# Layer norms of a hybrid backbone step: the context piece moves from VectorE to GpSimd, half of the third piece from ScalarE to VectorE

## The chip, the cores and the metric

One core of one Trainium2 chip. The metric is the device time of one execution in microseconds. The engines are TensorE (PE, with its weight loads as PEld), VectorE (DVE), ScalarE (ACT), GpSimd (POOL) and SyncE (SP), which issues most of the DMAs. Each engine runs its own program in order; semaphores tie them together.

## The reference, cut to what matters

Two layers act on 128 context tokens and 512 latent tokens of width 1024. Each layer mixes tokens and then runs a feed-forward part, and after each of the two stands

```python
x = layer_norm(alpha * x + gate * y, ln_g, ln_b)   # mean and variance over the 1024 features
h = x * (1 + scale) + shift                        # per group: context or latent
```

where `y` is the output of the mixer or of the feed-forward part and `h` is what the next part multiplies with its weights. The kernel keeps x transposed, features on the partitions (8 blocks of 128, `KT`) and the 640 tokens (`NT`) along the free axis.

## The kernel before, in words

**Three norms of this form** are in the kernel: norm 1 (layer 0 after its mixer, ahead of the first FFN product), norm 2 (layer 0 after its FFN, ahead of the next layer's input projection) and norm 3 (layer 1 after its mixer, ahead of the router of the experts). The last norm of all has other code.

**Pieces.** `PIECES` (L648) cuts the 640 tokens into four column pieces: 0 (128 latent tokens), 1 and 2 (192 latent tokens each) and 3, the 128 context tokens. As all 8 feature blocks are handled at once, an elementwise operation on a piece has 128x1024 or 128x1536 elements. PE forms the mean of every token, spread over all partitions, by products with a constant matrix (`average`, L2918) into one PSUM bank. Then for each piece:

- DVE subtracts the mean (L1782 to L1783, `centred`). The last of the four frees the mean's bank.
- ACT squares the piece into a work buffer `z` (`square`, L1469), PE averages the squares (`variance`, L2927), and ACT makes 1/sqrt(var + eps) of it in two passes, Ln and Exp (`root`; `rstd_ready`).
- DVE multiplies the piece by it (`scale`, L1765; `scaled`).
- The modulation z = x * gain + shift has one instruction per feature block. DVE does four blocks of pieces 0 and 1 and all eight of piece 3; ACT does the other four of pieces 0 and 1 and all eight of piece 2 (`modulated`, L1770 on DVE).
- ACT rounds z to f16 as the upper half (`upper_of`; `hi_ready`), DVE subtracts that from z for the lower half (`lower`, L1777; `h_ready`).
- PE multiplies the piece with its weights as soon as `h_ready` counts it (`by_pieces`, L2352): 48 matmuls for two blocks of outputs, in the order of the pieces. In norm 3 PE runs the router on the pieces instead.

After the pieces DVE runs `residual` (L1797): eight instructions (four in norm 3, the other four amid the routing) that apply the norm's gain to x for the next residual sum.

**Order of the work.** Nothing is planned: each engine's program is written out by hand, and an instruction waits at the head of its engine's queue until its semaphore counts far enough. `L.do` issues an instruction and waits until it has ended, `L.need(s)` waits for one more signal of `s`, `L.full(job)` for a PSUM job of PE, `L.done(job)` until its bank is free again.

**Weights and POOL.** A weight block comes by DMA into one of three slots of `wbuf`. ACT scales it and makes its upper half in f16 (`w_hi`), POOL subtracts that for the lower half (`lower`, L827, and in the FFN loop L1000; `w_lo`). PE waits for `w_lo` before it uses a block, L2959 in the FFN's slab loop and through `split_piece` (L2335, L2419) in the projection; SP waits for it before it loads the next block into the slot (L733, and `freed`). In POOL's program the last lowerings of a layer's mixer (L986) are followed by the FFN's slab loop, which begins with the three lowerings of the first slab; after the slab loop the next layer begins with the lowerings of qa0 and qa1. In layer 1 POOL has nothing more to do until the routing has given each token its slots.

Most helpers record their line, so the profile shows DVE's tensor_tensor as L1687, its tensor_scalar as L1691 and PE's matmuls as L2328.

Of the kernel before, what the change touches and what calls it, by code (L numbers as in the profile page):

```python
# [15 lines left out]
ALU = mybir.AluOpType  # L16
ACT = mybir.ActivationFunctionType
# [5 lines left out]
P = 128  # L23
D = 1024
KT = D // P
# [263 lines left out]
def backbone_kernel(nc, x_prompt, x_sample, cache_k, cache_v, state_gdn, state_hgrn, c, c_ctx, w_mod, b_mod, w_in,  # L289
# [12 lines left out]
    with ctx:  # L302
        where = [(nc.sbuf_base + 31) // 32 * 32]

        def sb(name, shape):
            t = nc.alloc_sbuf_tensor_at(name, shape, F32, offset=where[0])
            ADDR[name] = where[0]
            where[0] += (int(np.prod(shape[1:])) * 4 + 31) // 32 * 32
            return t

        def over(name, shape, at, dt=F32):
            return nc.alloc_sbuf_tensor_at(name, shape, dt, offset=at)
# [8 lines left out]
        xT = sb("xT", [P, KT, NT])  # L321
# [33 lines left out]
        mrstd = over("mrstd", [P, NT], SPARE)  # L355
# [36 lines left out]
        def cst(name, *shape):  # L392
            o, w = CONST_AT[name]
            return mem(const, o, *(shape + (w // int(np.prod(shape)),)))
# [16 lines left out]
        mean = cst("mean").broadcast_to([P, P])  # L411
# [14 lines left out]
        rstd = mem(mix, NE * NT + 4 * NT, NT)  # L426
        nbuf = [mem(mix, 0, KT, NT), mem(mix, 8192, KT, NT)]
# [37 lines left out]
        def mixed(i, k):  # L465
# [54 lines left out]
            "f_in f_ln lf_ready l2_sq l2_r l2_ready ab_in ab_exp la_ready "  # L520
            "eg_ready dm_in dm_exp kg_ready egl_ready kd_ready qg_ready cs_ready t_ready t_turned lt_ready "
            "hg_ready lp_hi lp_lo kk_exp kk_ready kw_ready qb_ready qe_ready ke_ready ac_ready ah_ready o_zero o_sq oc_ready oc_sq rs_ready o_ready "
            "near_in wide_ready ltc_ready tt_ready t5_act t6_act ah_clear centred sq_ready rstd_ready scaled xn_ready v_in v_exp "
            "hot_ready m_hot g2_out zero_in id_ready x1_first x1_out picked_ready slots_ready tiles_ready gates_ready xs_out "
            "m_hi13 m_lo13 m_hi2 m_lo2 m_xt m_xhi m_xlo m_up m_silu m_act m_ahi m_alo m_turn m_at "
            "m_down m_yact m_ydve row_in xr_in dg_ready y_psum y_mul lnv_ready lnr_ready lnb_ready").split()}
# [87 lines left out]
        def heads_of(state, f):  # L614

            return state.rearrange("d (r f) k v -> f k (d r) v", f=2)[f]

        def head(S, f):
            return S[f * HD:(f + 1) * HD]
# [28 lines left out]
        PIECES = ((0, slice(0, 128)), (0, slice(128, 320)), (0, slice(320, LAT)), (1, slice(LAT, NT)))  # L648
# [174 lines left out]
        def _(pool):  # L823
            L = Lane(pool, "pool_chain")
            g = nc.gpsimd
# [8 lines left out]
            def send(l, S, dst):  # L834

                for f in range(2):
                    pool.dma_start(heads_of(dst[0, l], f), head(S, f)).then_inc(sg["out_done"], 16)

            for l in range(DEPTH):
# [28 lines left out]
                for x, (n, t) in enumerate(units):  # L868
                    L.done(f"{l}.O{n}_{t}")
                    c = slice(n * P, (n + 1) * P)  # L870
# [115 lines left out]
                for what in OUT_PIECES:  # L986
                    lower(l, what)
                    if what == "wo1":
                        L.done(f"{l}.hs4")
                        send(l, SH, new_sh)  # L990
                if l % 2:
                    continue
                base, sbase = PS_BASE[l], SPLIT_BASE[l]
# [12 lines left out]
                    slab(s)  # L1006
                L.made["w_lo"] = sbase + 3 * SLABS[l]
                L.took["w_hi"] = sbase + 3 * SLABS[l]

            pool.wait_ge(sg["slots_ready"], 1)  # L1010
            pool.wait_ge(sg["zero_in"], 16 * MT)
# [12 lines left out]
            for s in range(MS + 3):  # L1024
                if s >= 6 and s % MQ == 2:
                    j = (s - 6) // MQ
# [7 lines left out]
                if s % MQ == 0 and 2 <= s // MQ + 2 < MT:  # L1034
                    j = s // MQ
# [11 lines left out]
        def _(act):  # L1047
            L = Lane(act, "act_chain")
            a = nc.scalar
# [49 lines left out]
            s = L.full("par")  # L1099
# [11 lines left out]
            for l in range(DEPTH):  # L1111
                J = lambda name: f"{l}.{name}"
# [17 lines left out]
                for h in range(2):  # L1130
                    for part, t0, t1 in (("a", 0, 4), ("b", 4, 5)):
                        j = J(f"f{h}{part}")
                        s = L.full(j)[:, 0:(t1 - t0) * 256].rearrange("p (t n) -> p t n", n=256)
# [3 lines left out]
                for t in range(6):  # L1137
                    s = L.full(J(f"b{t}"))
# [10 lines left out]
                for part, t0, t1 in (("a", 0, 4), ("b", 4, 5)):  # L1149
                    j = J(f"i{part}")  # L1150
# [63 lines left out]
                for x, (n, t) in enumerate(units):  # L1214
                    w = window(n)[2]
                    j = J(f"T{n}_{t}")
# [211 lines left out]
                s = L.full(J("rsL"))  # L1428
# [16 lines left out]
                def norm(i):  # L1445

                    z, r = nbuf[l % 2], mrstd[:, :] if l % 2 else rstd
                    at, _ = norm_of(l, i)

                    def root(v):  # L1450

                        j, c = J(f"var{i}{'abcd'[v]}"), PIECES[v][1]
                        L.free(a.activation(r[:, c], L.full(j)[:, 0:c.stop - c.start], ACT.Ln, bias=eps[:, 0:1]), j)
                        L.do(a.activation(r[:, c], r[:, c], ACT.Exp, scale=-0.5), "rstd_ready")

                    def modulated(v, ks):

                        g_, c = PIECES[v]
                        L.need("scaled")
                        for k in ks:  # L1460
                            L.do(a.activation(z[:, k, c], xT[:, k, c], ACT.Identity, scale=lnm[at][:, 0, k, g_:g_ + 1],  # L1461
                                              bias=lnm[at][:, 1, k, g_:g_ + 1]))

                    def upper_of(v):

                        c = PIECES[v][1]
                        L.do(a.activation(h2[0][:, :, c], z[:, :, c], ACT.Copy), "hi_ready")

                    def square(v):  # L1469

                        c = PIECES[v][1]
                        L.done(J(f"mean{i}")) if v == 3 else L.need("centred")
                        L.do(a.activation(z[:, :, c], xT[:, :, c], ACT.Square), "sq_ready")

                    square(0)
                    square(1)
                    root(0)
                    square(2)
                    root(1)
                    modulated(0, range(4, KT))  # L1480
                    L.need("scaled")
                    upper_of(0)
                    square(3)
                    root(2)
                    modulated(1, range(4, KT))
                    root(3)
                    L.need("scaled")
                    upper_of(1)
                    modulated(2, range(KT))
                    upper_of(2)  # L1490
                    L.need("scaled")
                    upper_of(3)
# [91 lines left out]
            for s in range(MS + 3):  # L1584
                if s >= 6 and s % MQ == 2:
                    j = (s - 6) // MQ
# [95 lines left out]
        def _(dve):  # L1682
            L = Lane(dve, "dve_chain")
            v_ = nc.vector

            def tt(o, x, y, op, to=None, job=None):
                ins = v_.tensor_tensor(o, x, y, op)  # L1687
                L.free(ins, job) if job else L.do(ins, to)
# [66 lines left out]
            def norm(l, i):  # L1755

                n, _ = norm_of(l, i)
                z, r = nbuf[l % 2], mrstd[:, :] if l % 2 else rstd
                j = f"{l}.mean{i}"
                s = L.full(j)  # L1760

                def wide(v, c):
                    return v[:, c].unsqueeze(1).broadcast_to([P, KT, c.stop - c.start])

                def scale(v):  # L1765
                    c = PIECES[v][1]
                    L.need("rstd_ready")
                    tt(xT[:, :, c], xT[:, :, c], wide(r, c), ALU.mult, to="scaled" if v < 3 else None)

                def modulated(v):  # L1770
                    g, c = PIECES[v]
                    n_k = KT if v == 3 else 4
                    for k in range(n_k):
                        ts(z[:, k, c], xT[:, k, c], lnm[n][:, 0, k, g:g + 1], ALU.mult, lnm[n][:, 1, k, g:g + 1], ALU.add,
                           to="scaled" if k == n_k - 1 else None)

                def lower(v):  # L1777
                    c = PIECES[v][1]
                    L.need("hi_ready")
                    tt(h2[1][:, :, c], z[:, :, c], h2[0][:, :, c], ALU.subtract, to="h_ready")  # L1780

                for v, (_, c) in enumerate(PIECES):  # L1782
                    tt(xT[:, :, c], xT[:, :, c], wide(s, c), ALU.subtract, to="centred", job=j if v == 3 else None)  # L1783
                scale(0)
                modulated(0)
                scale(1)
                lower(0)
                modulated(1)
                scale(2)
                scale(3)  # L1790
                lower(1)
                modulated(3)
                lower(2)
                lower(3)
                residual(l, i, range(4 if l % 2 else KT))

# [31 lines left out]
            for l in range(DEPTH):  # L1828
                J = lambda name: f"{l}.{name}"
# [29 lines left out]
                for t in range(6):  # L1859
# [9 lines left out]
                    for w in range(CONV):  # L1869
# [3 lines left out]
                        else:  # L1873
                            stt(cv[:, t, :], pad[:, t, w:w + CVW], par[:, at:at + 1], cv[:, t, :], ALU.mult, ALU.add,
                                to="conv_done" if (t, w) == (5, CONV - 1) else None)
# [18 lines left out]
                for t in range(5):  # L1894
                    s = L.full(J(f"rot{t}"))
# [85 lines left out]
                wide = lambda j: L.full(J(j)).rearrange("p (m i) -> p m i", m=8)  # L1981
# [103 lines left out]
                for i in range(7):  # L2085
# [19 lines left out]
                    if s_:  # L2105
                        n, j = i - 2, J(f"gs{i - 2}")
# [32 lines left out]
                for u in range(UNITS):  # L2139
# [16 lines left out]
                    j = J(f"A{u}")  # L2156
                    s = L.full(j).rearrange("p (f i) -> p f i", f=2)[:, :, 0:192]
# [18 lines left out]
                for m in range(KT):  # L2176
                    s = L.full(J(f"wo{m}"))
                    for g, a0, a1 in groups:
                        stt(xT[:, m, a0:a1], s[:, a0:a1], modT[:, l, 16 + m, g:g + 1], xT[:, m, a0:a1], ALU.mult, ALU.add,
                            job=J(f"wo{m}") if g else None)  # L2180
# [73 lines left out]
            for s in range(MS + 3):  # L2254
                if s >= 6 and s % MQ == 2:
                    j = (s - 6) // MQ
# [904 lines left out]
```

## Time and profile before

| | us |
|---|---|
| median of 3 runs | 2382.66 |
| lowest, highest run | 2378.59, 2385.62 |
| span of the profiled execution, first to last instruction | 2378.1 |
| PE busy in the span | 2118.8 (89%) |
| DVE busy | 1449.5 (61%) |
| ACT busy | 1283.3 (54%) |
| POOL busy | 754.2 (32%) |

The page of the profile gives no other time of the profiled execution than its span, which is 0.5 below the fastest run and 4.6 below the median. Busy shares are averages over stages with different limits. The rows below are of the stages of the norms: norm 1 from 659 to 692, norm 2 from 1129 to 1163, norm 3 from 1703 to 1734 us after the start of the span.

### The profile page before, as it was taken

The numbers are of one execution on the slowest core, as the hardware profiler recorded it, in microseconds if no ns is written. First come the engines' busy times: TensorE is split into PE (matmuls) and PEld (weight loads), VectorE is DVE, ScalarE is ACT, GpSimd is POOL, SyncE is SP. The second block draws the span as 40 slices with busy tenths as digits, with TensorE's granted clock in tenths as the row PEclk, the third lists the DMA queues.
The fourth block names the chain that finished last, engine by engine and source line by source line (L and its number), as shares of the span: only waits on it lengthen the run. The fifth ranks groups of instructions, "written<-read, shape, count | busy, mean of one in ns | idle before, by whom it ended". The sixth has DMA issues, their size and how long they took to land.

```text
span 2378.1 us, 54636 instructions
## 1 busy us (share of the span) xinstructions
PE 2118.8 (89%) x23130; PEld 1305.1 (55%) x23130; DVE 1449.5 (61%) x1797; ACT 1283.3 (54%) x1665; POOL 754.2 (32%) x556
## 2 busy tenths in 40 slices
PE   5999787978989999999899878878869999999994
PEld 3756456745565555555675558645544444444442
DVE  3254656668261221215558667595379999999985
ACT  3443554556453333423543665465368877778763
POOL 0332115433404242423233236422023333333332
PEclk8999898988999999999999989998979999999997
DMA  9352680020303131315231000100456777990014
GB/s 285 121 174 77 212 285 28 4 58 8 106 17 106 53 106 53 106 53 166 77 103 39 1 10 4 41 21 22 140 223 223 238 265 276 330 335 34 36 65 183
DMA packets 215529, 278.48 MB, mean 117 GB/s; under 512 B 28321, under 2 KB 188941, under 8 KB 215183
## 3 DMA queue, kind: packets, MB, share of 16 engines
q1 hardware_dynamic: 203776, 243.60, 31.5%
q0 software_dynamic: 8432, 29.89, 3.4%
q8 instruction: 166, 2.72, 0.5%
q10 hardware_dynamic: 3103, 1.85, 0.3%
q14 instruction: 52, 0.43, 0.1%
HBM read 368.36 MB, written 29.11 MB: 167 GB/s over the span
## 4 chain that ended last, share of the span: by engine, by line
PE 53%; issue 16%; DVE 13%; POOL 8%; ACT 7%; DMA 2%; SPq 1%; POOLq 0%; DVEq 0%; ACTq 0%
PE ps L2328 50%; POOL mix L1000 6%; DVE mix L1695 1%; DVE arena L1687 1%; DVE mix L1687 1%; DMA wbuf<-in_w_mod 1%; POOL mix L1003 1%; DVE small L1910 1%; DVE arena L1691 1%; SPq L727 1%; DVE mix L1849 1%; DMA const<-in_w_mod 1%; ACT mix L1461 1%; PE ps L3097 1%; PE ps L3073 1%
## 5 line engine op out<-in xcount | busy, mean ns | idle before, releaser
L2328 PE MATMUL ps<-hT,mix 128*128 128x512 f16 (+2 forms) x3024 | 376.7, 287 | 25.0 <-DVE hT L1687 11.8
L2328 PE MATMUL ps<-w,xgT 128*128 128x512 f16 x1632 | 366.3, 381 | 5.3 <-DVE w L2228 5.3
L2228 DVE SCALAR_TENSOR_TENSOR w<-wst,w 128x2048 f16<-128x2048 f32 x136 | 309.8, 2318 | 25.6 <-ACT w L1558 25.5
L2328 PEld LDWEIGHTS ps<-hT,mix 128*128 128x128 f16 x3024 | 227.1, 99 | 172.9 <-issue 22.2
L1032 POOL TENSOR_TENSOR a<-aval,a 128x256 f16<-128x256 f32 x68 | 158.3, 2328 | 370.4 <-ACT a L1606 370.4
L2328 PEld LDWEIGHTS ps<-w,xgT 128*128 128x128 f16 x1632 | 157.7, 98 | 184.5 <-issue 9.6
L1558 ACT ACTIVATE w<-wst 128x2048 f16<-128x2048 f32 x136 | 251.5, 1898 | 9.6 <-DMA xs_rows<-htok,slot_i 9.6
L2328 PE MATMUL ps<-mix 128*128 128x512 f16 (+5 forms) x1856 | 204.7, 288 | 15.7 <-POOL mix L1003 8.8
L2328 PE MATMUL ps<-hT,arena 128*128 128x128 f16 (+1 forms) x1440 | 200.7, 300 | 1.1 <-DVE const L1687 1.1
L2328 PE MATMUL ps<-w2m,aT 128*128 128x512 f16 x816 | 187.2, 379 | 3.8 <-DVE aT L2266 3.8
L2328 PEld LDWEIGHTS ps<-mix 128*128 128x128 f16 (+3 forms) x1856 | 121.3, 123 | 90.4 <-POOL mix L1003 12.4
L2234 DVE SCALAR_TENSOR_TENSOR w2m<-wst,w2m 128x2048 f16<-128x2048 f32 x68 | 155.7, 2290 | 15.0 <-ACT w2m L1566 14.6
L2192 DVE SCALAR_TENSOR_TENSOR mix<-ps,mix 128x640 f32<-128x640 f32 x22 | 18.1, 825 | 238.6 <-PE ps L2328 238.6
L831 POOL TENSOR_TENSOR arena<-wbuf,arena 128x2048 f16<-128x2048 f32 x24 | 99.8, 4157 | 195.7 <-ACT arena L1063 195.6
L2328 PEld LDWEIGHTS ps<-hT,arena 128*128 128x128 f16 x1440 | 111.3, 98 | 88.0 <-issue 5.8
L1000 POOL TENSOR_TENSOR mix<-wbuf,mix 128x2048 f16<-128x2048 f32 x33 | 134.4, 4089 | 57.0 <-ACT mix L1510 56.8
L2328 PEld LDWEIGHTS ps<-w2m,aT 128*128 128x128 f16 x816 | 79.6, 98 | 100.2 <-DVE aT L2266 4.7
L1566 ACT ACTIVATE w2m<-wst 128x2048 f16<-128x2048 f32 x68 | 129.4, 1902 | 0.2 <-PE ps L2328 0.2
L2328 PE MATMUL ps<-arena 64*32 64x32 f32 (+5 forms) x4320 | 104.7, 219 | 22.0 <-issue 18.4
L1003 POOL TENSOR_TENSOR mix<-mix 128x640 f16<-128x640 f32 x22 | 30.7, 1396 | 256.8 <-ACT mix L1519 256.8
L2199 DVE TENSOR_TENSOR arena<-arena,ps 128x640 f32<-128x640 f32 x80 | 65.6, 821 | 73.7 <-PE ps L2328 73.7
L2328 PEld LDWEIGHTS ps<-arena 64*32 64x32 f32 (+3 forms) x4320 | 69.8, 116 | 54.1 <-issue 41.9
(359 smaller groups left out, 3546.3 us busy)
## 6 DMA issues: line engine op xcount, KB each, us to landing
wst<-in_moe_w SPq DMA_DIRECT2D x204, 1024.0 KB
wbuf<-in_w_mod SPq DMA_DIRECT2D x40, 1024.0 KB
wbuf<-in_ffn_w SPq DMA_DIRECT2D x33, 1024.0 KB
wbuf<-in_w_in SPq DMA_DIRECT2D x20, 1024.0 KB
xs_rows<-in_table SPq DMA_DIRECT2D x17, 512.0 KB, 6.4
ys_rows<-yb POOLq DMA_DIRECT2D x17, 512.0 KB, 4.2
wbuf<-in_w_out SPq DMA_DIRECT2D x32, 256.0 KB
xg<-xs_rows POOLq DMA_DIRECT2D x16, 512.0 KB, 5.5
```

The source lines that it names most:

```text
L727: sp.dma_start(o, i).then_inc(w_full[slot], 64 // len(parts))
L831: L.do(g.tensor_tensor(split_parts(what)[1], wpiece(WP[f"{l}.{what}"][0], n), split_parts(what)[0], ALU.subtract), "w_lo")
L1000: g.tensor_tensor(v[1], wpiece(j), v[0], ALU.subtract).then_inc(sg["w_lo"], 1)
L1003: g.tensor_tensor(a2[1][:, t], gbuf[:, t], a2[0][:, t], ALU.subtract).then_inc(sg["a_lo"], 1)
L1032: g.tensor_tensor(a16[:, s % 2, 1, :], aval[:, s % 2, :], a16[:, s % 2, 0, :], ALU.subtract).then_inc(sg["m_alo"], 1)
L1558: a.activation(quarter(s, p)[0], staged(s, p), ACT.Copy, scale=WS).then_inc(sg["m_hi13"], 1)
L1566: a.activation(w2p[s % 2][0], staged(s, 2), ACT.Copy, scale=WS).then_inc(sg["m_hi2"], 1)
L1687: ins = v_.tensor_tensor(o, x, y, op)
L2199: v_.tensor_tensor(yacc[:, m], yacc[:, m], ps[:, b, 0:NT], ALU.add).then_inc(ps_free[b], 1)
L2228: v_.scalar_tensor_tensor(out=q[1], in0=staged(s, p), scalar=WS, in1=q[0], op0=ALU.mult, op1=ALU.subtract).then_inc(sg["m_lo13"], 1)
L2234: v_.scalar_tensor_tensor(out=q[1], in0=staged(s, 2), scalar=WS, in1=q[0], op0=ALU.mult, op1=ALU.subtract).then_inc(sg["m_lo2"], 1)
L2328: return mm_(o, w, x, start=first, stop=last, skip_group_check=True)
```

## The change

In each of the three norms POOL subtracts the mean from piece 3 and multiplies it by its 1/sqrt. POOL can't read the mean's bank, so ACT first copies its 128 context columns into `z`. POOL's new step stands in its program after the last lowerings of the mixer, and in layer 0 once more after the slab loop. ACT modulates only blocks 4 to 7 of piece 2; DVE does blocks 0 to 3. DVE now ends with piece 3: both lower halves of pieces 1 and 2 come ahead of its modulation.

```diff
@@ POOL
                         send(l, SH, new_sh)
+
+                def context_piece():
+
+                    c, r = PIECES[3][1], mrstd[:, :] if l % 2 else rstd
+                    mid = nbuf[l % 2][:, 0, c]
+                    L.need("mean_copied")
+                    L.do(g.tensor_tensor(xT[:, :, c], xT[:, :, c], mid.unsqueeze(1).broadcast_to([P, KT, P]), ALU.subtract),
+                         "ctx_piece")
+                    L.need("rstd_ready", 4)
+                    L.do(g.tensor_tensor(xT[:, :, c], xT[:, :, c], r[:, c].unsqueeze(1).broadcast_to([P, KT, P]), ALU.mult),
+                         "ctx_piece")
+
+                context_piece()
                 if l % 2:
                     continue
...
                     slab(s)
                 L.made["w_lo"] = sbase + 3 * SLABS[l]
                 L.took["w_hi"] = sbase + 3 * SLABS[l]
+                context_piece()
 
@@ ACT
                     def square(v):
 
                         c = PIECES[v][1]
-                        L.done(J(f"mean{i}")) if v == 3 else L.need("centred")
+                        if v == 3:
+                            L.need("ctx_piece", 1)
+                            L.took["ctx_piece"] += 1
+                        elif v == 2:
+                            L.done(J(f"mean{i}"))
+                        else:
+                            L.need("centred")
                         L.do(a.activation(z[:, :, c], xT[:, :, c], ACT.Square), "sq_ready")
 
+                    c = PIECES[3][1]
+                    L.do(a.activation(z[:, 0, c], L.full(J(f"mean{i}"))[:, c], ACT.Copy), "mean_copied")
                     square(0)
...
                     L.need("scaled")
                     upper_of(1)
-                    modulated(2, range(KT))
+                    modulated(2, range(4, KT))
+                    L.need("scaled")
                     upper_of(2)
@@ DVE
-                    tt(xT[:, :, c], xT[:, :, c], wide(r, c), ALU.mult, to="scaled" if v < 3 else None)
+                    tt(xT[:, :, c], xT[:, :, c], wide(r, c), ALU.mult, to="scaled")
...
-                for v, (_, c) in enumerate(PIECES):
-                    tt(xT[:, :, c], xT[:, :, c], wide(s, c), ALU.subtract, to="centred", job=j if v == 3 else None)
+                for v, (_, c) in enumerate(PIECES[:3]):
+                    if v == 2:
+                        L.need("mean_copied")
+                    tt(xT[:, :, c], xT[:, :, c], wide(s, c), ALU.subtract, to="centred", job=j if v == 2 else None)
                 scale(0)
                 modulated(0)
                 scale(1)
                 lower(0)
                 modulated(1)
                 scale(2)
-                scale(3)
+                modulated(2)
                 lower(1)
+                lower(2)
+                L.took["rstd_ready"] += 1
+                L.need("ctx_piece", 2)
                 modulated(3)
-                lower(2)
                 lower(3)
                 residual(l, i, range(4 if l % 2 else KT))
```

## Rows read from the trace of the kernel before

**Rows 1.** Chain of waits, 1100 to 1300 us: start, duration, what.
```profile
1156.31 59.29 PE ps L2328 x600
```

**Rows 2.** Timeline of norm 1: start us, duration us, engine, line, operation [idle before <- releaser].
```profile
640.12 12.23 POOL L1000 TENSOR_TENSOR mix<-wbuf,mix 128x2048 f16<-128x2048 f32 x3 [9.87 <-ACT mix L1510]
...
659.09 6.05 DVE L1687 TENSOR_TENSOR xT<-xT,ps 128x1024 f32<-128x1024 f32 x4 [2.16 <-PE ps L2328]
...
673.72 1.76 DVE L1687 TENSOR_TENSOR xT<-xT,mix 128x1536 f32<-128x1536 f32 x1
673.72 2.84 PE L2328 MATMUL ps<-hT,mix 128*128 128x128 f16 x48
...
675.38 0.31 ACT L1454 ACTIVATE mix<-mix 128x128 f32<-128x128 f32 x1
...
677.24 4.61 ACT L1461 ACTIVATE mix<-xT,const 128x192 f32<-128x192 f32 x8
677.31 1.76 DVE L1687 TENSOR_TENSOR hT<-mix,hT 128x1536 f16<-128x1536 f32 x1 [0.29 <-ACT hT L1467]
679.11 3.03 DVE L1691 TENSOR_SCALAR mix<-xT,const 128x128 f32<-128x128 f32 x8
...
679.12 4.13 PE L2328 MATMUL ps<-hT,mix 128*128 128x192 f16 x48 [2.56 <-DVE hT L1687]
681.88 2.57 ACT L1467 ACTIVATE hT<-mix 128x1536 f16<-128x1536 f32 x2
683.47 3.02 DVE L1687 TENSOR_TENSOR hT<-mix,hT 128x1536 f16<-128x1536 f32 x2 [1.33 <-ACT hT L1467]
...
685.28 14.91 PE L2328 MATMUL ps<-hT,mix 128*128 128x192 f16 x155 [2.02 <-DVE hT L1687]
```

**Rows 3.** Groups by shape: POOL in the whole span, DVE from 655 to 700 us.
```profile
L985 POOL TENSOR_TENSOR mix<-hT 128x1024 f32<-128x1024 f32 x2 | 3.8, 1892 | 10.1 <-DVE states L1975 10.1
...
L1691 DVE TENSOR_SCALAR mix<-xT,const 128x192 f32<-128x192 f32 x4 | 1.5, 378 | 0.1
```

**Rows 4.** Timeline of DVE and POOL in layer 1's projection.
```profile
1233.65 4.07 POOL L831 TENSOR_TENSOR arena<-wbuf,arena 128x2048 f16<-128x2048 f32 x1 [9.49 <-ACT arena L1063]
1233.89 6.52 DVE L1687 TENSOR_TENSOR extra<-mix,lbt 128x2560 f32<-128x2560 f32 x1
...
1240.44 2.83 DVE L1687 TENSOR_TENSOR mix<-mix,extra 128x2560 f32<-128x2560 f32 x1
...
1246.16 1.50 DVE L1691 TENSOR_SCALAR extra<-mix 128x2560 f32<-128x2560 f32 x1
...
1246.70 4.89 POOL L831 TENSOR_TENSOR arena<-wbuf,arena 128x2048 f16<-128x2048 f32 x1 [8.97 <-ACT arena L1063]
...
1247.69 5.25 DVE L1691 TENSOR_SCALAR extra<-extra 128x2560 f32<-128x2560 f32 x1
```

**Rows 5.** Timeline of DVE and POOL in the first FFN slab.
```profile
712.84 8.14 POOL L1000 TENSOR_TENSOR mix<-wbuf,mix 128x2048 f16<-128x2048 f32 x2 [4.50 <-ACT mix L1510]
714.31 0.82 DVE L2199 TENSOR_TENSOR arena<-arena,ps 128x640 f32<-128x640 f32 x1 [0.81 <-PE ps L2328]
```

**Rows 6.** Timeline of norm 2 and of POOL ahead of it.
```profile
1114.61 8.22 POOL L831 TENSOR_TENSOR mix<-wbuf,mix 128x2048 f16<-128x2048 f32 x2 [5.39 <-ACT mix L1063]
...
1144.75 1.76 DVE L1687 TENSOR_TENSOR xT<-xT,mix 128x1536 f32<-128x1536 f32 x1
...
1146.41 0.31 ACT L1454 ACTIVATE mix<-mix 128x128 f32<-128x128 f32 x1
```

**Rows 7.** Timeline of norm 3's end: half of the residual, and the first step of the routing.
```profile
1731.27 2.56 DVE L1691 TENSOR_SCALAR xT<-xT,const 128x640 f32<-128x640 f32 x4
...
1733.96 0.20 DVE L1691 TENSOR_SCALAR rts<-ps 128x40 f32<-128x40 f32 x1
```

**Rows 8.** Windows at the experts' start: each engine's busy us (x), PEclk, DMA share, GB/s.
```profile
1760.00:1762.00 2.00, 2.00 (x6) 0.73 (x5) 2.00 (x2) 0.00 (x0) 1.70 (x2) 0.50 0.99 389
1762.00:1764.00 2.00, 2.00 (x9) 0.75 (x7) 2.00 (x1) 0.00 (x0) 1.70 (x2) 0.75 0.83 336
```

More of the change, by code:

```diff
@@ L522, in backbone_kernel @@
             "hg_ready lp_hi lp_lo kk_exp kk_ready kw_ready qb_ready qe_ready ke_ready ac_ready ah_ready o_zero o_sq oc_ready oc_sq rs_ready o_ready "
-            "near_in wide_ready ltc_ready tt_ready t5_act t6_act ah_clear centred sq_ready rstd_ready scaled xn_ready v_in v_exp "
+            "near_in wide_ready ltc_ready tt_ready t5_act t6_act ah_clear centred mean_copied ctx_piece sq_ready rstd_ready scaled xn_ready v_in v_exp "
             "hot_ready m_hot g2_out zero_in id_ready x1_first x1_out picked_ready slots_ready tiles_ready gates_ready xs_out "
```

## The prediction

> **What bounds the kernel now.** I read the page first: PE is the busiest engine, but such shares are averages. Then the chain of waits, then the timelines of the three norms, since the change touches nothing else. Each norm is a serial relay: TensorE (PE) leaves the mean, VectorE (DVE) and ScalarE (ACT) pass four column pieces to each other, and PE starts the next product piece by piece. In the chain of waits of norm 2 the relay is followed by 59.29 us of PE work in one block of 600 matmuls [rows 1]: what the relay ends later, the stage behind it ends later, with no slack to eat it. So the question for each norm is when PE has finished its last piece: 685.28 + 4.13 + 2.84 = 692.25 in norm 1 and, with the same durations, 1156.31 + 6.97 = 1163.28 in norm 2 [rows 1, 2].
>
> The same rows show where POOL stands [rows 2]. It lowered the three weight blocks of the first FFN slab from 640.12 to 652.35, before norm 1 began at 659.09, and was then idle. Ahead of norm 2 it lowered the next layer's qa0 and qa1, 8.22 us from 1114.61 [rows 6]. PE must have the first of these blocks before it can use piece 0.
>
> **The change, part by part.**
>
> Removed from DVE: one of the four centrings (a quarter of 1536, 1536, 1024, 1024 columns out of 6.05 us [rows 2], so about 1.2) and one scaling of the same size. The centring's end lets DVE scale piece 0 earlier in norm 1, but the next root comes no earlier, so I cost this at nothing. Removed from ACT: half of its eight modulations of the third piece, 4.61 / 2 = 2.30 us [rows 2]. Added to ACT: a copy of 128 columns, priced by the 0.31 of a pass of that size [rows 2]; the centring of piece 0 (1.23) runs beside it and ACT waits for that anyway, so nothing. Added to DVE: four modulations of 192 columns, 4 x 0.38 [rows 3]. Added to POOL: two operations of 128x1024 f32, 1.89 each by the only POOL row of that shape [rows 3]. Its operands here have a broadcast in them, so 1.2 (DVE's time) to 2.4 bounds each; I take 1.89.
>
> The Trainium skill, GPSIMD Engine Reference, section Engine selection, speaks against such a move: elementwise work belongs on VectorE, GpSimd being about twice as slow. The trace here gives 1.89 against 1.23, a factor of 1.5; at twice, 2.5 us, the sum below would be 1.2 us larger.
>
> The subtraction runs at about 659.5 to 661.4, beside DVE's centrings. These read one operand from PSUM. The nearest row is DVE L2199, also with PSUM: 0.82 us while POOL was lowering [rows 5], as elsewhere. So I take 0; the other bound is one wait of 1.89 per norm.
>
> **The moved queue.** This is the large term. POOL's queue is in order, and the new step stands in front of the lowerings. Its second half waits for the fourth root, 675.38 + 0.31 = 675.69 in norm 1 and 1146.41 + 0.31 = 1146.72 in norm 2 [rows 2, 6]. Behind that wait stand three lowerings of 4.08 (12.23 / 3) in norm 1 and two of 4.11 in norm 2. PE waits for the first; SyncE's next weight loads wait for each, but ACT takes those blocks only after all products of the first slab (norm 1) or after the products of qa0, qa1 and kv (norm 2), which move as much, so nothing for them. ACT's own wait for the subtraction (its fourth square) ends at 661, ten us before it comes to it; DVE's wait for the scaled piece, with the modulation, the last low half and the residual behind it, ends at 677.6, before it comes to that.
>
> At that moment DVE is doing its four new modulations k0 to k3 (from 675.51, right after the scaling of piece 2 [rows 2]) and then the low half of piece 1, which PE needs. The contention rows [rows 4] show what POOL and DVE do to each other: a DVE tensor_tensor that starts 0.24 into a POOL lowering takes 6.52 where the same shape alone takes 2.83, and a tensor_scalar takes 5.25 against 1.50; the POOL lowering that started inside a tensor_scalar took 4.89 against 4.07. So one waits for the other's whole instruction, and they take turns; each handover overlaps by about 0.14 (4.07 - 0.24 = 3.83 against 6.52 - 2.83 = 3.69).
>
> Norm 1, in turns: k0 to 675.89; POOL's scaling (1.89 - 0.14) to 677.64; k1 (0.38 - 0.14) to 677.88; lowering (4.08 - 0.14) to 681.82; k2 to 682.06; lowering to 686.00; k3 to 686.24; lowering to 690.18; low half of piece 1 (1.76 - 0.14) to 691.80. PE could do piece 0 from 681.9, but piece 1 only from 691.85, and then 4.13 + 4.13 + 2.84 = 11.10 to 702.95. Against 692.25 that is **+10.7**. The context piece is ready in time: 691.80 + 1.76 + 3.03 (its modulation) + 1.06 (its upper half, 1024 of the 2560 columns of 2.57) + 1.23 = 698.9, and PE reaches it at 700.1. That cover is 1.2 us; without it PE would wait for the difference. The residual moves with it, and the next DVE work waits for PE.
>
> Norm 2: scaling of piece 2 ends at 1144.75 + 1.76 = 1146.51 [rows 6]; k0 to 1146.92, POOL's scaling to 1148.67, k1 to 1148.91, qa0 to 1152.88, k2 to 1153.12, qa1 to 1157.09, k3 to 1157.33, low half to 1159.12, PE to 1159.17 + 11.10 = 1170.27: **+7.0**.
>
> Norm 3 has no lowering behind it. Here the order counts: DVE modulates the context piece after the low half of piece 2. Piece 2 is ready 2.30 earlier, but then 3.03 + 1.06 and some 0.1 of handovers follow where before the last low half came at once: the last low half ends 1.9 later. Half of the residual follows it, 2.56 from 1731.27 [rows 7], and then the routing, which began at 1733.96. Now it begins at 1731.27 + 1.9 + 2.56 = 1735.7: **+1.7**, passed on to the slots that the gather waits for.
>
> **The clock.** PE now stands still from about 673.7, where it began piece 0, to 681.8 and again before piece 1. After the idle time ahead of the experts PE's granted clock was 0.50 for one stretch and 0.75 in the next [rows 8], so 2 + 1 = 3 us of it at the lower level of 1.2 GHz. I take the same here: 3 / 2 = **1.5** more in norm 1, where piece 1 starts from standing. Nothing in norm 2, where the slow start falls on piece 0, which has to wait for piece 1 anyway. Bounds: 0, and 1.5 in each norm.
>
> **Sum:** 10.7 + 7.0 + 1.7 + 1.5 = **20.9 us**. The profiled execution has a span of 2378.1, close to the fastest run and 4.6 under the median of 2382.66. I expect a span of 2399.0, and a median of 2382.66 + 20.9 = **2403.6**.
>
> **The rivals.**
> - *No turns, only the queue.* If the small modulations slip past POOL, the cost is the late first lowering alone: 675.69 + 1.89 + 4.08 = 681.7, then all of PE's pieces, 2.84 + 11.10 = 13.94, to 695.6: +3.4. Norm 2 likewise: 1146.72 + 1.89 + 4.11 + 13.94 = 1166.7, +3.4. With norm 3, and the clock in one or both norms, 8.5 to 11.5: 2391 to 2394. For it: no row has modulations of 192 columns beside POOL. Against it: the same kinds on both engines in [rows 4]. Chance 0.17.
> - *Heavier.* The queue and the turns cost as forecast, and the centrings wait for the subtraction too (3 x 1.89 = 5.7), and the clock is low in both norms (1.5), and POOL takes 0.5 longer for each scaling: some 8 more, 2412. Chance 0.08.
> - *Not slower.* The lowering could be free if POOL's scaling and the first lowering were done before piece 0 is wanted at 673.7 [rows 2], that is if the fourth root came by 673.7 - 4.08 - 1.89 = 667.7. Then ACT's saved 2.30 would count: PE would end each of norms 1 and 2 about 0.6 earlier (piece 1 a little later by POOL's scaling, piece 2 without a gap), norm 3 stays +1.7: +0.5 in all, 2383, and -1.2 if the routing hides that. The trace has the fourth root at 675.69, eight us too late. Chance 0.06.
> - The rest, 0.69, is the forecast. That the change does less than it says I see no room for: the new step stands ahead of the lowerings in POOL's own program.
>
> **How the numbers follow.** A run of this kernel can tell about 0.3%, 7.1 us, from no change, so "same" ends at 2389.8. Both slower rivals and the forecast lie above: 0.94 together. Of that 0.02 goes to "same", as the no-turns case ends close to the edge, which leaves 0.92 slower; of the 0.06 of the third rival 0.02 goes to faster, in case more of ACT's saving counts than I see, so same 0.06. The range goes from the lower edge of the no-turns case to the heavier one, 2390 to 2412.
>
> **What would show it.** In the profile after: POOL's two new operations in each norm, the second at about 675.8 or stretched to begin with; the first lowering only after it, near 678; DVE's modulations of the third piece spread over some 10 us in norm 1, one or more of them at about 4 us instead of 0.38; PE's piece 1 starting at about 692 in norm 1 and 1159 plus the shift before it in norm 2; the residual of norm 3 ending about 1.7 later against its root. I am wrong if the lowerings run before the fourth root, if piece 1 starts before 685 in norm 1, or if the modulations keep their 0.38 beside the lowerings.

## The result, and the profile after

The changed kernel has a median of **2398.88 us** (five runs, 2395.41 to 2404.51) against 2382.66 of the kernel before in the same session (five runs, 2376.93 to 2386.36): a ratio of **1.0072, 95% interval 1.005 to 1.0094**. It is slower by some 16 us. The profiled execution took 2395.41 us, with a span of 2393.6, 15.5 above the 2378.1 of before.

To find those 15.5 us I cut both spans where DVE begins to subtract a mean (the centring of piece 0), where the routing begins, and at the end:

| us | start to norm 1 | norm 1 to norm 2 | norm 2 to norm 3 | norm 3 to routing | routing to end |
|---|---|---|---|---|---|
| before | 659.09 | 469.82 | 574.19 | 30.86 | 644.14 |
| after | 657.44 | 480.06 | 581.01 | 32.72 | 642.37 |
| difference | -1.65 | +10.24 | +6.82 | +1.86 | -1.77 |

So the loss sits in the stretches that the three norms open. PE's products of the squares, which run in some profiles at a lower clock (last section), took the same in these two: 8.88 us in norm 2, 3.78 for piece 3 in norm 3. They are not in the differences. Norm 1 in the timeline of the changed kernel (start us, duration us, engine, line, operation, idle time before with its releaser), to be set beside [rows 2]:

```profile
657.37 0.28 ACT L1496 ACTIVATE mix<-ps 128x128 f32<-128x128 f32 x1 [10.99 <-PE ps L2355]
657.44 4.80 DVE L1710 TENSOR_TENSOR xT<-xT,ps 128x1024 f32<-128x1024 f32 x3 [2.16 <-PE ps L2355]
657.79 2.36 POOL L997 TENSOR_TENSOR xT<-xT,mix 128x1024 f32<-128x1024 f32 x1 [29.19 <-ACT mix L1496]
...
673.88 7.23 DVE L1714 TENSOR_SCALAR mix<-xT,const 128x192 f32<-128x192 f32 x4
674.20 2.35 POOL L1000 TENSOR_TENSOR xT<-xT,mix 128x1024 f32<-128x1024 f32 x1 [14.05 <-ACT mix L1468]
...
676.81 13.78 POOL L1013 TENSOR_TENSOR mix<-wbuf,mix 128x2048 f16<-128x2048 f32 x3 [0.26 <-POOL xT L1000]
681.05 5.26 PE L2355 MATMUL ps<-hT,mix 128*128 128x128 f16 x48 [8.80 <-POOL mix L1013]
681.15 11.06 DVE L1710 TENSOR_TENSOR hT<-mix,hT 128x1536 f16<-128x1536 f32 x2
...
686.71 4.13 PE L2355 MATMUL ps<-hT,mix 128*128 128x192 f16 x48 [0.39 <-DVE hT L1710]
692.24 3.03 DVE L1714 TENSOR_SCALAR mix<-xT,const 128x128 f32<-128x128 f32 x8
692.26 4.13 PE L2355 MATMUL ps<-hT,mix 128*128 128x192 f16 x48 [1.42 <-DVE hT L1710]
696.52 1.23 DVE L1710 TENSOR_TENSOR hT<-mix,hT 128x1024 f16<-128x1024 f32 x1 [1.25 <-ACT hT L1481]
```

Read it from the POOL rows. Its second operation starts at 674.20, when the fourth root is there, and only then come the three lowerings, from 676.81; before, they had ended before the norm began. PE stands 8.80 us for the first. DVE's four modulations of piece 2 take 7.23 where four alone take 1.5 [rows 3], and the two lower halves take 11.06, some 5.5 each where one alone takes 1.76. PE's last piece starts at 697.80 and takes 2.84: it ends 43.20 after the first centring, 10.0 later than before (33.16).

Norm 2 in the timeline after, to be set beside [rows 6], shows the same with two lowerings:

```profile
1155.14 11.07 DVE L1714 TENSOR_SCALAR mix<-xT,const 128x192 f32<-128x192 f32 x4
...
1155.46 2.35 POOL L1000 TENSOR_TENSOR xT<-xT,mix 128x1024 f32<-128x1024 f32 x1 [15.26 <-ACT mix L1468]
...
1157.88 8.20 POOL L831 TENSOR_TENSOR mix<-wbuf,mix 128x2048 f16<-128x2048 f32 x2
...
1162.00 5.30 PE L2355 MATMUL ps<-hT,mix 128*128 128x128 f16 x48 [8.49 <-POOL mix L831]
```

The chain of waits from 1150 to 1330 us after, to be set beside [rows 1], shows which of these rows set the end:

```profile
1155.55 2.38 DVE mix L1714
1157.96 4.11 DVE mix L1714
1162.10 4.12 DVE mix L1714
1166.24 1.77 DVE hT L1710
1168.05 63.25 PE ps L2355 x648
```

Three modulations that need 0.38 each stand in the chain with 2.38, 4.11 and 4.12: each is the rest of one POOL instruction (2.35 for the scaling, 4.10 for a lowering) and then itself. The block of PE work follows without a gap, so all of it is paid. SyncE's next loads of FFN weights start later as well, at 681.18 instead of 644.37, but that costs nothing beside it: the stage after norm 1 is 10.24 longer, and PE's last piece there ended 10.0 later.

Norm 3's end in the timeline after, to be set beside [rows 7]:

```profile
1748.64 2.56 DVE L1714 TENSOR_SCALAR xT<-xT,const 128x640 f32<-128x640 f32 x4
1751.23 0.20 DVE L1714 TENSOR_SCALAR rts<-ps 128x40 f32<-128x40 f32 x1
```

The first centring was at 1718.51, so the routing begins 32.72 after it, where it was 30.86 before. The residual is as long as before; it starts later.

### The profile page after: what moved, and what is told of

Same layout as the page of the kernel before. It is cut to its first block, busy times and chain, and to the rows that moved or that the text cites. A ratio compares the mean times of both kernels' runs of the same rounds, so it can differ in the third digit from the quotient of the medians.

```text
span 2393.6 us, 54654 instructions
## 1 busy us (share of the span) xinstructions
PE 2125.1 (89%) x23130; PEld 1309.8 (55%) x23130; DVE 1478.2 (62%) x1803; ACT 1277.6 (53%) x1656; POOL 767.3 (32%) x562
## 4 chain that ended last, share of the span: by engine, by line
PE 54%; issue 15%; DVE 14%; POOL 8%; ACT 7%; DMA 2%; SPq 1%; POOLq 0%; DVEq 0%; ACTq 0%
PE ps L2355 52%; POOL mix L1013 5%; DVE mix L1718 1%; DVE arena L1710 1%; DVE mix L1714 1%; DVE mix L1710 1%; DVE small L1937 1%; DVE arena L1714 1%; POOL mix L1016 1%; SPq L727 1%; DVE mix L1876 1%; DMA const<-in_w_mod 1%; PE ps L3124 1%; DVE small L1710 1%; PE ps L3100 1%
## 5 line engine op out<-in xcount | busy, mean ns | idle before, releaser
L2355 PE MATMUL ps<-hT,mix 128*128 128x512 f16 (+2 forms) x3024 | 381.8, 289 | 36.9 <-POOL mix L831 17.3
L2355 PE MATMUL ps<-mix 128*128 128x512 f16 (+5 forms) x1856 | 204.5, 288 | 15.4 <-POOL mix L1016 8.8
```

The lines of the kernel that those rows point to most:

```text
L2355: return mm_(o, w, x, start=first, stop=last, skip_group_check=True)
```

## The experiments

The prediction's theory is the moved queue: the lowerings come late because POOL waits for the fourth root ahead of them, and then DVE and POOL take turns. The rivals are that POOL's arithmetic itself, or the work moved from ACT to DVE, costs the time.

**The lowerings first.** The change, with POOL's three lowerings of the first slab put ahead of the new step in norm 1, and those of qa0 and qa1 ahead of it in norm 2.

```diff
-                context_piece()
...
+                lowered(0, range(3))
+                context_piece()
+                rounded(0)
+                with pool.Fori(1, SLABS[0]) as s:
                     slab(s)
...
+                lower(l + 1, "qa0")
+                lower(l + 1, "qa1")
                 context_piece()
```

> POOL makes the first slab's three lowerings ahead of its context piece in norm 1, and those of qa0 and qa1 ahead of it in norm 2; the rest is the change. Measure: from DVE's first centring to the end of PE's last piece, before 33.2 us (norm 1) and 34.4 us (norm 2), with the change 43.2 and 41.7. Queue theory (the lowerings behind the context piece are the cost): 32 to 34 and 33 to 35, and only norm 3's 1.9 us stays; ratio to the kernel before 0.999 to 1.0015. Rival (GpSimd's slower arithmetic, 2.36 us for an operation that took VectorE 1.23, or the new order of the tail, is the cost in itself): both norms stay above 37, ratio above 1.003.

Measured: 2382.73 against 2380.92, ratio 1.0013 (1.0001 to 1.0025). The stage after norm 1 is 1.3 longer than before and that after norm 2 is 0.4 shorter, where the change has +10.2 and +6.8. The 0.4 holds 1.2 of a higher clock in norm 2's squares (last section); without it that stage would be some 0.8 longer. Norm 2's last piece ends 34.5 after its first centring, within the 33 to 35 expected. Its timeline of norm 1 (first centring at 656.33):

```profile
672.76 3.62 DVE L1725 TENSOR_SCALAR mix<-xT,const 128x192 f32<-128x192 f32 x4
673.08 2.35 POOL L998 TENSOR_TENSOR xT<-xT,mix 128x1024 f32<-128x1024 f32 x1 [14.11 <-ACT mix L1479]
...
676.42 1.76 DVE L1721 TENSOR_TENSOR hT<-mix,hT 128x1536 f16<-128x1536 f32 x1
...
678.23 25.47 PE L2366 MATMUL ps<-hT,mix 128*128 128x192 f16 x240 [4.42 <-DVE hT L1721]
```

POOL's operation takes the same 2.35, and one of the four modulations waits for it, but there is no lowering to take turns with: 3.62 for the four. PE then runs the pieces in one go from 678.23. Its last piece ends 34.5 after the first centring, a little past the 32 to 34 expected: at full clock it would be 678.23 + 11.10 - 656.33 = 33.0, and the clock adds the rest. The windows of this stretch (each engine's busy us, granted clock, DMA share, GB/s):

```profile
678.00:680.00 2.00, 1.77 (x14) 1.71 (x15) 1.78 (x2) 0.28 (x1) 0.00 (x0) 0.67 0.00 0
680.00:682.00 2.00, 2.00 (x15) 1.90 (x14) 1.82 (x6) 0.00 (x0) 0.00 (x0) 0.50 0.00 0
```

After standing 4.42 us PE starts piece 1 with the clock at 0.67 and then 0.50, its lower level of 1.2 GHz; that costs 34.5 - 33.0, about 1.5 (piece 1 alone took 5.78 instead of 4.13).

**The wait alone.** The kernel before with one line at each of the two places, no work moved.

```diff
                 if l % 2:
                     continue
...
+                L.need("rstd_ready", 4)
...
                 L.took["w_hi"] = sbase + 3 * SLABS[l]
+                L.need("rstd_ready", 4)
```

> The kernel before, with one thing added: in each norm POOL waits for the fourth root before it goes on, so the lowerings come as late as with the change, and no work is moved. Measure as before: first centring to the end of PE's last piece. Turns theory: DVE's scaling of the context piece, low half of piece 1 and modulations each meet a lowering; norm 1 41 to 44 (before 33.2, with the change 43.2), norm 2 38 to 40.5 (34.4, 41.7), ratio 1.005 to 1.0075. Queue-only rival: only the late first lowering, norm 1 36 to 38, norm 2 37 to 38, ratio 1.002 to 1.0035. A third reading, that the moved work itself matters: norm 1 under 35, ratio under 1.001.

Measured: 2396.1 against 2379.13, ratio 1.0062 (1.0038 to 1.0085). The two stages are 12.15 and 5.67 longer than before, 17.8 together, where the change has 17.06. So the wait, with no operation moved at all, costs what the change costs. Norm 1 in its timeline (first centring at 659.31):

```profile
677.37 14.50 POOL L1001 TENSOR_TENSOR mix<-wbuf,mix 128x2048 f16<-128x2048 f32 x3 [46.90 <-ACT mix L1456]
...
678.67 5.25 DVE L1689 TENSOR_TENSOR hT<-mix,hT 128x1536 f16<-128x1536 f32 x1 [0.29 <-ACT hT L1469]
...
683.95 10.30 DVE L1693 TENSOR_SCALAR mix<-xT,const 128x128 f32<-128x128 f32 x8
...
696.11 16.18 PE L2330 MATMUL ps<-hT,mix 128*128 128x192 f16 x153 [5.37 <-DVE hT L1689]
```

POOL waits 46.90 for the root of ACT; the turns then hit the low half of piece 1 (5.25) and the modulations of piece 3 (10.30 against 3.03). PE's last piece ends 45.3 after the first centring, beyond the 41 to 44 expected: 43.8 by the durations at full clock, and the granted clock was 0.50 from 696 to 698 and 0.67 from 698 to 700, after PE had stood for 5.37. Another 1.1 comes from ahead of the wait: the products of the squares ran at a lower clock here, 8.92 in one block where the kernel before has 2.05 + 0.22 + 5.47. Norm 2's last piece ends 39.2 after its first centring, within 38 to 40.5; there it is the kernel before that has the lower clock in the squares (8.88), by 1.2, so over both norms this cancels.

**Only the first lowering at once.** The change, but in norm 1 the second and third lowerings wait until all lower halves are done, so that only one turn with a lowering is left.

```diff
+                lowered(0, range(1))
+                pool.wait_ge(sg["h_ready"], TT + 4)
+                lowered(0, range(1, 3))
+                rounded(0)
...
```

> The change, but in norm 1 only the first lowering follows the context piece at once; the other two wait until all four pieces are ready. Turns theory (POOL and DVE wait for each other's instructions, so the second and third lowering hold up the low halves): PE's last piece ends about 40 us after the first centring instead of 43.2, and the low halves of pieces 1 and 2 take 1.8 each instead of 5.5; the lowerings then meet the residual, which costs up to 1 of it; ratio 1.005 to 1.0065. Queue-only rival (PE only waits for the first lowering): 43.2 stays, ratio 1.007.

Measured: ratio 1.008 (1.0055 to 1.0104), so no gain on the change's 1.0072. Its norm 1 does what was expected: PE's last piece ends 39.5 after the first centring where the change has 43.2, with both lower halves of pieces 1 and 2 at their own 1.77:

```profile
674.40 7.34 DVE L1726 TENSOR_SCALAR mix<-xT,const 128x192 f32<-128x192 f32 x4
...
677.15 4.06 POOL L1018 TENSOR_TENSOR mix<-wbuf,mix 128x2048 f16<-128x2048 f32 x1
...
681.77 3.55 DVE L1722 TENSOR_TENSOR hT<-mix,hT 128x1536 f16<-128x1536 f32 x2
...
690.90 12.65 DVE L1726 TENSOR_SCALAR xT<-xT,const 128x640 f32<-128x640 f32 x8
690.95 8.36 POOL L1018 TENSOR_TENSOR mix<-wbuf,mix 128x2048 f16<-128x2048 f32 x2 [9.74 <-DVE hT L1722]
```

The whole stage up to norm 2 gains 2.6 of those 3.7, since the two lowerings now meet the residual's modulations (12.65 for eight). The stretch from norm 2 to norm 3, which was not edited, is 2.9 longer than in the change, and that ate the gain. Whether that follows from the edit further back isn't settled. Stretches without an edit do differ between profiles (the one ahead of norm 1 is from 656 to 664 us long), so the ratio of this run doesn't decide; the timeline does, and it bears out the turns.

**Only the subtraction moved.** POOL subtracts; DVE scales piece 3 itself, after the low half of piece 2. POOL has nothing to wait for but the copy of the mean.

```diff
-                    L.need("rstd_ready", 4)
-                    L.do(g.tensor_tensor(xT[:, :, c], xT[:, :, c], r[:, c].unsqueeze(1).broadcast_to([P, KT, P]), ALU.mult),
-                         "ctx_piece")
...
                 lower(2)
-                L.took["rstd_ready"] += 1
-                L.need("ctx_piece", 2)
+                L.need("ctx_piece", 1)
+                scale(3)
                 modulated(3)
```

> POOL only subtracts the mean; VectorE scales the context piece as before the change. So POOL no longer waits for the fourth root, and the lowerings run right after the subtraction, from about 3 us after the first centring, while DVE works on pieces 0 and 1. Turns theory: DVE's scalings and modulations wait for lowerings, norm 1 ends at 37 to 41 (before 33.2), norm 2 at 36 to 39 (before 34.4), ratio 1.002 to 1.005. Queue-only rival: the first lowering is done 7 us after the first centring, 7 before PE wants it, so 33 to 34 and 34 to 35, ratio under 1.001.

Measured: ratio 1.0058 (1.0041 to 1.0075), above what was expected. PE's last pieces end 42.3 and 38.5 after their first centrings, the first 1.3 past its range and the second inside it. Each ran in good part at the lower clock (granted 0.50 from 702.8 to 706.2 and from 1177.3 to 1180.7), after PE had stood for 2.54, and took 4.39 and 4.48 instead of 2.84. Norm 3 adds more: its routing begins 34.38 after the first centring, where the kernel before has 30.86, though no lowering runs there; DVE's scaling of piece 3 now stands behind the low half of piece 2. The expectation had not priced that. Its norm 1 (first centring at 663.91):

```profile
664.26 2.37 POOL L997 TENSOR_TENSOR xT<-xT,mix 128x1024 f32<-128x1024 f32 x1 [29.19 <-ACT mix L1492]
...
666.88 13.10 POOL L1010 TENSOR_TENSOR mix<-wbuf,mix 128x2048 f16<-128x2048 f32 x3 [0.26 <-POOL xT L997]
...
672.09 8.75 DVE L1710 TENSOR_SCALAR mix<-xT,const 128x128 f32<-128x128 f32 x4
```

The lowerings, released early, meet DVE's modulations of piece 0 instead: 8.75 for four that take 1.5 alone. So even the short wait for the mean in front of the queue is dear, as it moves the lowerings from ahead of the norm to within it.

**Norm 3 alone.** The change in norm 3, the kernel before in norms 1 and 2. The cut shows POOL's part; ACT and DVE are switched by the layer in the same way.

```diff
-                context_piece()
                 if l % 2:
+                    L.took["rstd_ready"] = 8
+                    context_piece()
+                if l % 2:
                     continue
...
```

> The change in norm 3 alone; norms 1 and 2 are those of the kernel before. Order theory (the context piece comes last on DVE): the routing begins 32.7 us after the first centring instead of 30.9, the span grows by 1 to 2, ratio 1.0004 to 1.0008, which three rounds can hardly tell from 1. Rival (the scatter to the experts' rows hides it): the routing begins late by the same, the experts' first product does not; ratio 1.0000.

Measured: ratio 1.0002 (0.999 to 1.0014). The routing begins 32.96 after the first centring (before 30.86, after 32.72), and the stretch behind it is 1.96 shorter. Norm 3's own 2 us are there, and they don't reach the end in this run.

**The order in DVE.** The kernel with the lowerings first, and DVE modulating piece 3 before the low half of piece 2 again.

```diff
                 lower(1)
-                lower(2)
                 L.took["rstd_ready"] += 1
                 L.need("ctx_piece", 2)
                 modulated(3)
+                lower(2)
                 lower(3)
```

> The lowerings ahead of POOL's context piece, and DVE modulates the context piece ahead of the low half of piece 2, as before the change. Order theory for norm 3: the routing begins 30.6 us after the first centring instead of 32.0 to 32.7. Norms 1 and 2 stay as with the lowerings ahead (PE has no gap from piece 1 on): 33 to 34.6. Rival (the order is nothing, POOL's scaling makes norm 3 late): 32.0 or more. Ratio 0.999 to 1.0015 by either.

Measured: ratio 1.0016 (1.0003 to 1.0029); the routing begins 30.68 after the first centring of norm 3 where the other order has 32.00. To compare these with the kernel before, the clock has to be taken out. Before and in the change PE averaged piece 3's squares in 3.78, mostly at its lower level (granted clock 0.50 from 1716 to 1718 before); in both kernels with the lowerings first it took 2.05. The products and the fourth root before:

```profile
1715.86 3.78 PE L2328 MATMUL ps<-mix,const 128*128 128x128 f32 x16 [2.65 <-ACT mix L1473]
1720.14 0.31 ACT L1454 ACTIVATE mrstd<-mrstd 128x128 f32<-128x128 f32 x1
```

after:

```profile
1735.54 0.31 ACT L1468 ACTIVATE mrstd<-mrstd 128x128 f32<-128x128 f32 x1
```

with the lowerings first:

```profile
1714.02 2.05 PE L2366 MATMUL ps<-mix,const 128*128 128x128 f32 x16 [2.65 <-ACT mix L1504]
1717.57 0.31 ACT L1479 ACTIVATE mrstd<-mrstd 128x128 f32<-128x128 f32 x1
1733.27 0.20 DVE L1725 TENSOR_SCALAR rts<-ps 128x40 f32<-128x40 f32 x1
```

and with the order put back as well:

```profile
1721.79 0.31 ACT L1479 ACTIVATE mrstd<-mrstd 128x128 f32<-128x128 f32 x1
1736.17 0.20 DVE L1725 TENSOR_SCALAR rts<-ps 128x40 f32<-128x40 f32 x1
```

From the end of the fourth root to the routing it is 13.51 before, 15.38 in the change, 15.39 with the lowerings first, and 14.07 with the order put back. So the order in DVE makes 1.32 of norm 3's delay of some 1.88. The other 0.56 wasn't tried by itself; the four modulations, of which one waits for POOL's scaling, are still there. In the total neither shows.

**The useful part without POOL.** The kernel before; ACT and DVE each modulate half of pieces 2 and 3.

```diff
-                    modulated(2, range(KT))
+                    modulated(2, range(4, KT))
+                    modulated(3, range(6, KT))
+                    L.need("scaled")
                     upper_of(2)
+                    L.took["scaled"] -= 1
+                    modulated(3, range(4, 6))
...
-                    n_k = KT if v == 3 else 4
+                    n_k = 4
...
                 lower(1)
+                modulated(2)
                 modulated(3)
...
```

> The kernel before without anything on POOL: ACT and DVE each modulate half of the third and half of the context piece, and DVE takes the low half of piece 1 first. If the serial relay is what bounds each norm, piece 2 is ready 1.2 us earlier in all three: norm 1 31.9 instead of 33.2, norm 2 1.2 less, the routing 1 to 1.5 earlier; 3 to 4 us in all, ratio 0.998 to 0.999. Rival (PE's pieces bound the norm already, as piece 1 comes no earlier): no difference, ratio 0.9995 to 1.0005.

Measured: 2377.96 against 2379.13, ratio 0.9992 (0.9979 to 1.0006). PE's last piece ends 32.15 after the first centring of norm 1 (before 33.16) and the routing begins 30.45 after that of norm 3 (30.86). In norm 2 the last piece ends 32.1 after (34.4), but 1.2 of that is the clock in the squares. The relay is shorter by about a microsecond, which this measurement can't tell from nothing. No version here beats the kernel before by more than its interval.

## Why the prediction was right or wrong

The forecast was 2403.6 in a range of 2390 to 2412; the median is 2398.88. The mechanism held. Three terms were off in size (the turns of norm 1, the clock and POOL's operation), and gains outside the norms were left out.

- **The moved queue, the cause: shown.** Putting the lowerings first takes nearly all of it away, and the wait alone brings it all back.
- **The turns: shown.** Where a lowering met a DVE modulation or lower half, the one that came second waited for the rest of the other's instruction. The rival without turns would have cost 3.4 per norm; it was 10.0 and 7.3 by the end of PE's last piece. The Trainium skill, page SBUF — State Buffer, section Who interferes with whom, has the rule: VectorE and GpSimd share a pair of ports under an exclusive lock; a VectorE instruction in a two-port mode contends with GpSimd, and whoever issues first has the pair for the whole instruction while the other is fully blocked; one with two inputs in SBUF contends with a GpSimd instruction that reads SBUF. The trace agrees (4.11 for a modulation of 0.38 behind a lowering of 4.10, 5.5 for a lower half of 1.76). By the same section a VectorE instruction with at most one input in SBUF, outside the two-port modes, does not contend. The three centrings beside POOL's subtraction, with their other operand in PSUM, took 4.80 for 1536 + 1536 + 1024 columns, what they cost before, as the prediction's 0 for them had it. The modulations read one tensor too, and were blocked; by that section they would have to run in a two-port mode. [rows 4] fit that: a tensor_scalar of 2560 columns takes 1.50, a tensor_tensor 2.83.
- **Norm 1, forecast 10.7 + 1.5 = 12.2, measured 10.0.** The step that was mis-sized is the sequence of turns. It had one modulation between any two POOL instructions. The row of POOL's lowering starts 0.26 after its scaling ended, and in that gap DVE got a second modulation in; so the four ended in 7.23, one turn fewer, and PE reached piece 1 at 29.27 after the first centring instead of 32.76. Two waits that the sum did not have then took back 2.83: piece 2's low half met the third lowering (1.42 for PE), and the cover of 1.2 for piece 3, named in the forecast as what could go, was gone (1.41). That 10.0 comes so near to 10.7 is luck: 3.49 too much and 2.83 too little.
- **The clock, forecast 1.5 in norm 1, measured 0 there.** The windows of the changed kernel show it:

```profile
683.00:685.00 2.00, 2.00 (x22) 2.00 (x20) 2.00 (x1) 0.00 (x0) 2.00 (x1) 0.50 1.02 355
685.00:687.00 2.00, 1.61 (x17) 1.38 (x16) 1.97 (x2) 0.00 (x0) 2.00 (x2) 0.71 0.76 193
687.00:689.00 2.00, 2.00 (x27) 2.00 (x25) 2.00 (x1) 0.00 (x0) 2.00 (x1) 1.00 1.04 352
```

  The lower level fell on piece 0, which took 5.26 instead of 2.84 and had to wait for piece 1 in any case; piece 1 ran at 1.00, in its 4.13. The forecast let piece 1 start from standing, but piece 0 had ended only 0.39 before. In the two experiments where a piece did start after 4.42 and 5.37 of standing, about 1.5 appeared.
- **Norm 2, forecast +7.0, measured +7.3** by the end of PE's last piece and +6.82 by the stage. The turns are those forecast; POOL's scaling took 2.35 instead of the 1.89 worked with.
- **POOL's operation, forecast 1.89 between bounds of 1.2 and 2.4, measured 2.36.** The row of the same shape, without a broadcast operand, was the poorer guide: against DVE's 1.23 the factor is 1.92. The "about twice" of the Trainium skill, GPSIMD Engine Reference, section Engine selection, was nearer. Whether the broadcast makes the difference wasn't tried. With the lowerings first, the scaling still cost DVE one turn per norm: 3.62 for the four modulations that take 1.5 alone.
- **Norm 3, forecast +1.7, measured +1.86.** The forecast put all of it down to the order in DVE; that is 1.32 of it by the experiment, and the rest is open. That it is passed on to the end was neither shown nor excluded: where norm 3 alone was changed the total stood at 1.0002, with an interval that reaches to 1.0014 or 3.3 us, and in its profile the stretch behind gave the 2 us back.
- **Left out: 3.4 us of gains outside the norms**, -1.65 before norm 1 and -1.77 after the routing. In the profile after, POOL's ten scatters of tokens at the experts' start took 15.4 us from the first's start to the last's end, against 17.8; with norm 3 alone it was 14.8, but 17.8 in the run with the lowerings first, which has the same norm 3. What sets them stays open. The first stretch varies from 656 to 664 between kernels that are alike up to there in what DVE and PE do, cause open too.

The sum by stages: 20.9 less 1.96 (12.2 against 10.24), less 0.18, plus 0.16, less 3.42 gives the 15.5 of the two spans.

## What to carry to other kernels

Work given to an idle engine goes into a queue: before its own duration, price the wait at its head and list what stands behind it, since a single added wait, with no work moved, cost as much here as the whole change. Put work that is ready early, and wanted early, ahead of anything that waits for the relay. On VectorE and GpSimd count small instructions, not their time: each can cost one whole instruction of the other, so in norm 2 four of 0.38 us took 11 us beside one operation of 2.35 and two lowerings of 4.1.

## What was not expected of the hardware

The granted clock fell to the lower level in places that no edit touched. In norm 2 of the kernel before it was 0.64 and 0.51 from 1131 to 1135, in the products of the squares, which so ran 8.88 us in one block; in the kernel with the lowerings first it was 1.00 there, and the same 48 products took 2.05 + 0.16 + 5.47 = 7.68. The 16 products of piece 3's squares in norm 3 took 3.78 in some kernels and 2.05 in others in the same way. In a comparison of two profiles such a block is up to 1.2 us which can't be put down to the edit; what sets it is open. It explains why the stage of norm 2 came out 0.4 below before in that kernel.
